# One weight transfer in each layer of a two-layer encoder divided by partitions

## The edit

In both layers the transfer of matrices m = 60 and 61 (the two w1 of expert pair 10) becomes five: four of 8 partitions each (0 to 31), then one of the other 96. Each of the five raises the slot's semaphore by 16, and the counts waited for are raised to match.

```diff
+EVEN = 6 * 10
+EVEN_ROWS = 32
+assert all((("x", EVEN), ("x", EVEN + 1)) in [keys for keys, _, _ in st] for st in STREAM)
...
 for _keys, _s in LANDINGS:
-    _count[_s] = _count.get(_s, 0) + (32 if _s == HALVES else 16)
+    _parts = 2 if _s == HALVES else 1 + EVEN_ROWS // 8 if _keys[0][1:] == ("x", EVEN) else 1
+    _count[_s] = _count.get(_s, 0) + 16 * _parts
     LANDED.update({_key: (_s, _count[_s]) for _key in _keys})
...
         if len(slots) == 2:
             s = slots[0]
             dst = ring[:, s:s + 2, :].rearrange("p s n -> p (s n)") if s < RING else arena[:, tail0:tail0 + 2 * UNIT]
-            sp.dma_start(dst, src.rearrange("p x n -> p (x n)")).then_inc(sem, 16)
+            src = src.rearrange("p x n -> p (x n)")
+            rest = 0
+            if m == EVEN:
+                rest = EVEN_ROWS
+                for p in range(0, EVEN_ROWS, 8):
+                    sp.dma_start(dst[p:p + 8], src[p:p + 8]).then_inc(sem, 16)
+            sp.dma_start(dst[rest:], src[rest:]).then_inc(sem, 16)
             return
```

## The program it belongs to

```python
def _expert_dispatch(xt, expert_id, gates, w1, w3, w2):
    ...
    def expert_block(args):
        xblk, eid = args
        hid = jax.nn.silu(xblk @ w1[eid]) * (xblk @ w3[eid])
        return hid @ w2[eid]
    ...

def reference(x, mem, ...):
    h = x
    for l in range(DEPTH):
        h = h + hybrid_mixer(rms_norm(h, g_mix[l]), w_in[l], w_out[l], ...)
        h = h + memory_cross_attention(rms_norm(h, g_ca[l]), rms_norm(mem, g_mem[l]), ...)
        h = h + hierarchical_moe(rms_norm(h, g_moe[l]), moe_wg[l], moe_bg[l], moe_we[l], moe_be[l],
                                 moe_w1[l], moe_w3[l], moe_w2[l])
    return rms_norm(h, g_final)
```

## Baseline

| | |
|---|---|
| time, median of 3 | 1467.52 us (1466.3 to 1470.7) |
| profiled execution: its time, its span | 1467.16 us, 1465.3 us |
| TensorE matmul busy | 1227.9 us (84%) |
| TensorE weight load busy | 827.5 us (56%) |
| VectorE, ScalarE busy | 419.2 us (29%), 296.2 us (20%) |
| chain that ended last | TensorE 49%, DMA 43% |
| moved | 484.93 MB, mean 331 GB/s |
| TensorE clock granted, mean | 0.92 |

### Profiler output for the unedited kernel

The page is one execution under the profiler, slowest core; times in us unless marked ns, Lnnn a source line. Parts: engine busy times, 40 slices in busy tenths (PEclk is TensorE's granted clock), DMA queues, the critical chain, the costliest instruction groups (busy, mean ns, idle before and its releaser), DMA issues.

```text
span 1465.3 us, 21416 instructions
## 1 busy us (share of the span) xinstructions
PE 1227.9 (84%) x9424; PEld 827.5 (56%) x9424; DVE 419.2 (29%) x939; ACT 296.2 (20%) x669; POOL 35.3 (2%) x43
## 2 busy tenths in 40 slices
PE   9999999999696886677789999999866767767766
PEld 7786758577563454444358785867543434434433
DVE  3676102242021121121224783124212202112122
ACT  3464102121111111001122642222111001100112
POOL 0210000000000000000000400000000000000000
PEclk9999999989898988887899999999989888988888
DMA  9433655289999999999996241874999999999996
GB/s 326 162 115 144 238 203 219 114 337 432 429 430 429 430 431 428 429 431 430 434 347 222 83 152 58 345 286 165 434 428 430 431 432 427 429 432 430 433 429 250
DMA packets 53563, 484.93 MB, mean 331 GB/s; under 512 B 13796, under 2 KB 18140, under 8 KB 37724
## 3 DMA queue, kind: packets, MB, share of 16 engines
q1 hardware_dynamic: 53180, 482.99, 79.6%
q10 hardware_dynamic: 288, 0.52, 0.1%
HBM read 481.41 MB, written 2.10 MB: 330 GB/s over the span
## 4 chain that ended last, share of the span: by engine, by line
PE 49%; DMA 43%; DVE 3%; ACT 2%; issue 2%; SPq 0%; DVEq 0%; ACTq 0%
DMA arena<-in_moe_w 25%; DMA ring<-in_moe_w 17%; PE ps L1632 10%; PE ps L1108 9%; PE ps L1474 4%; PE ps L1529 4%; PE ps L1270 4%; PE ps L2062 3%; PE ps L1650 2%; PE ps L1446 2%; PE ps L1454 2%; DMA const<-in_moe_w 2%; PE ps L1119 1%; PE ps L1837 1%; PE ps L1880 1%
## 5 line engine op out<-in xcount | busy, mean ns | idle before, releaser
L1632 PE MATMUL ps<-ring,xnT 128*32 128x256 f32 x2560 | 203.5, 468 | 116.2 <-DMA ring<-in_moe_w 106.7
L1632 PEld LDWEIGHTS ps<-ring,xnT 128*32 128x32 f32 x2560 | 109.9, 129 | 206.1 <-issue 126.0
L1632 PE MATMUL ps<-arena,xnT 128*32 128x256 f32 x1424 | 117.2, 485 | 81.5 <-DMA arena<-in_moe_w 80.5
L1108 PE MATMUL ps<-xnT,ring 128*128 128x256 f32 (+1 forms) x768 | 170.5, 381 | 1.5 <-DVE xnT L471 1.1
L1108 PEld LDWEIGHTS ps<-xnT,ring 128*128 128x128 f32 (+1 forms) x768 | 141.1, 186 | 28.4 <-issue 5.3
L1977 DVE SCALAR_TENSOR_TENSOR arena<-arena,ps 128x256 f32<-128x256 f32 x32 | 13.5, 421 | 467.1 <-ACT arena L1925 467.1
L1632 PEld LDWEIGHTS ps<-arena,xnT 128*32 128x32 f32 x1424 | 62.8, 134 | 135.0 <-DMA arena<-in_moe_w 82.7
L1925 ACT ACTIVATE arena<-ps 128x256 f32<-128x256 f32 x32 | 12.3, 384 | 557.2 <-PE ps L1632 557.2
L2062 PE MATMUL ps<-ring,arena 128*32 128x256 f32 x1696 | 100.6, 389 | 18.9 <-ACT arena L1932 11.0
L1650 PEld LDWEIGHTS ps<-arena,xn 128*128 128x128 f32 x448 | 109.5, 335 | 10.4 <-issue 10.1
L1650 PE MATMUL ps<-arena,xn 128*128 128x128 f32 x448 | 113.4, 406 | 0.0
(11 more groups left out here) (291 smaller groups left out, 1222.3 us busy)
## 6 DMA issues: line engine op xcount, KB each, us to landing
ring<-in_moe_w SPq DMA_DIRECT2D x60, 4096.0 KB, 26.3
arena<-in_moe_w SPq DMA_DIRECT2D x26, 4096.0 KB, 24.0
ring<-in_moe_w SPq DMA_DIRECT2D x13, 2048.0 KB, 14.7
ring<-in_w_in SPq DMA_DIRECT2D x10, 2048.0 KB, 9.8
ring<-in_ca_wkv SPq DMA_DIRECT2D x7, 2048.0 KB, 9.6
ring<-in_w_out SPq DMA_DIRECT2D x4, 2048.0 KB, 8.1
ring<-in_ca_wq SPq DMA_DIRECT2D x4, 2048.0 KB, 12.0
ring<-in_ca_wo SPq DMA_DIRECT2D x4, 2048.0 KB, 19.6
```

Source lines behind the costliest of these rows:

```text
L1108: ins = pe.matmul(ps[0:m, 4 + n % 2, b * T:(b + 1) * T], w[:, k, c0 + b * P:c0 + b * P + m], xnT[:, k, :], start=(k == 0), stop=(k == NK - 1))
L1632: ins = pe.matmul(out, lhs(e, k), half_of(s, k, fh), start=(k == 0), stop=(k == NK - 1))
```

## Expected

The prediction took the kernel to be bound by its DMA transfers, sixteen engines busy at 430 GB/s. Levelling the stream ends would gain 2 x 2.2 = 4.4 us, to 1463.1 us, range 1460.5 to 1471.5.

## On the chip

Slower: a run takes 2.5% more time than it did.

The changed kernel takes 1504.32 us (1503.1 to 1505.56), the kernel before 1467.05 us in the same comparison: a ratio of 1.0252, 95% interval 1.0239 to 1.0266. The profiled span grew from 1465.3 to 1501.4 us.

A forecast was written before the change was run, and what follows sets the result against it.

The forecast's parts named there:

- Each row costs 1.2 us wherever it goes, and only the number of rows on each engine counts.: Expert stream, both layers: a 32 KB row takes 1.2 us; eight engines carry 10 rows, the others 6, where each had 8.
- An engine was taken to be held up by its own rows alone.: Expert stream: moved rows were to shift only when each half of the engines ends, 2.4 us later or sooner.
- Eight engines are late at the end, and if the receiving half is the early one, each layer gains 2.2 us.: Stream ends: eight engines work 4 to 5 us longer; moving 2.4 us of rows off them ends each stream 2.2 us earlier.
- the receiving half: The eight engines, always the same, that take all rows of the four eight-partition transfers: 10 rows each where they had 8.
- instruction fetches sit on them: Possible source of the late eight engines: 94 engine-us of fetches, a third in each stream, about 4 us of lateness.
- The rival of the forecast: The receiving half is already late, so each layer ends 2.4 us later, 4.8 us in all: 1472.3 us; slower given 0.21.

## Looking back

### Why the prediction was wrong

**The cause.** The kernel takes 37 us more because all sixteen DMA engines run at half their rate while rows of the divided transfer are under way: 211 GB/s in place of 430 for 31 us in the first layer, 205 for 32 us in the second. That is 32.5 us of the 36.1 us by which the profiled span grew; the rest was not followed up. What halves the rate is which partitions of SBUF the engines write at the same time. It is shown by a kernel in which one matrix pair came in four transfers of 16 partitions with the same source rows in both layers: in the first layer, written to partitions 32, 36, ... 92 and their neighbours (step 4), it ran at 432 GB/s, in the second, written to 0, 8, ... 120 and their neighbours (step 8), at 230. With eight transfers at step 8 in both layers the first layer ran at 224, so the layer is not the reason.

The Trainium skill, SBUF — State Buffer, section "Door 1: The DMA port swizzle (why [64,N] ≈ [32,N])", has 16 DMA ports, chosen by bits 4 to 2 and bit 6 of the partition number; step 4 from 32 on reaches all of them, step 8 only eight, and partitions 0 to 63 as many as 0 to 31. Where the map gives eight ports the traces agree: 230 GB/s at step 8, and 224 with two transfers of 64 partitions. They agree less with the number of ports elsewhere. Sixteen neighbouring partitions reach four ports by the map, for which that section has about 109 GB/s; the trace has 157 to 203 in stretches of 5 us, with rows of whole transfers among them. And by an estimate from the map, 96 partitions dealt out in blocks of six neighbours would reach 13 or 14 ports, with two engines on some of them; with one transfer of 32 and one of 96 the rate was 214 all the same. So two engines on one port, with all others held up behind them, would fit the half rate better than the number of ports reached; this was not shown. How rows are dealt out is inferred from these rates in every case: no trace here names the engine of a row.

**Each row costs 1.2 us wherever it goes, and only the number of rows on each engine counts.** This is the step that failed. The forecast (1463.1 us) put the cost of a new assignment of engines to partitions at nothing. A row took about 2.5 us. With the four short transfers put into one of 32, the shares of all engines were equal again, and the kernel still took 1497.6 us (ratio 1.0208). What fits all runs is that a whole transfer of 128 partitions is dealt out so that each engine writes a group of its own, and that a division into blocks of partitions deals the rows out anew, so that engines meet. The Trainium skill, DMA: Bandwidth & Descriptors, section "The descriptor swizzle", describes this dealing for the 128-partition transfer: each engine writes one port, four neighbouring partitions and the four that lie 32 further on. No run here shows it directly.

**An engine was taken to be held up by its own rows alone.** This failed too. In the trace of the changed kernel none of the 191 rows of 32 KB that started from 574 to 604 us took under 2.0 us, and the divided pair has only 128 rows: those of the neighbouring, whole transfers were slow too. So the division of 4 MB had about 6.5 MB (211 GB/s for 31 us) moved at half the rate in each layer. That engines queue behind writes which can't drain is an explanation that fits, but it is not shown; no run here looked inside that path. The Trainium skill, DMA: Bandwidth & Descriptors, section "Back-pressure in remote DMA", says of writes between cores that a saturated SBUF port clogs the path back to the engines.

**Eight engines are late at the end, and if the receiving half is the early one, each layer gains 2.2 us.** The rows did move as this step had it, as far as the ends show; the gain did not come. Before, 16 engines were at work on the second layer's weights at 1444 us, 8 at 1447 and 1448, and the last until 1451.1, with a busy share of about one half for 4 us. After, the share fell from 0.87 to 0.19 within 4 us, with no stretch of eight engines. With one transfer of 32 and one of 96, where the shares are equal, that stretch is there again (0.51 and 0.45 for 4 us). But TensorE waits for the last engine, and in the changed kernel two engines were still at it at 1485 us and one until 1487.1. The kernel with equal shares was even 6.7 us faster than the one with the moved rows. What makes eight engines late in the kernel before was not settled; that instruction fetches sit on them was an estimate and was not tried.

**The rival of the forecast** (the receiving half is the late one, 1472.3 us) had the wrong mechanism and an eighth of the loss. Both it and the forecast knew only the moved rows, and the range, which ended at 1471.5 us, did not even take in the rival.

**How the cause was nearly missed.** One transfer with other distances in memory was slow (1498.5 us), and so was a division into 32 and 96 partitions with the old distances (1499.6 us). Both were designed on the guess that each engine owns eight neighbouring partitions. The first had most likely changed the partitions of each engine unawares: a source written in 16 groups that can't be merged into plain rows behaves as if dealt out in blocks. A plain 128-partition transfer with rows 64 KB apart ran at 424 GB/s, a grouped one with the old distance of 256 KB between its groups at 223 to 228: the distance in memory was not the matter.

### What to carry to other kernels

In a stream that runs at full DMA rate, keep a large transfer whole over all 128 partitions, with a source whose rows are evenly spaced. If it must be divided, divide it by columns (419 GB/s here) and not into blocks of neighbouring partitions (128 to 224); sixteen partitions at step 4 from 32 on ran at 432. When a busy share stays at 0.98 to 1.00 but GB/s fall by half, look at the time of one packet and at which partitions are written together. Before a division is used to level engines by 2 us, ask whether it keeps the assignment of engines to partitions.

### What was not expected of the hardware

- One divided pair of 4 MB halves the rate of all 16 engines, and of the transfers beside it, for about 31 us. The rate comes back gradually as its last rows end: rows that start at 603.3 us take 2.3 us, those from 606.3 us on 1.21, and from 606 to 616 us the rate is 424 GB/s.
- A source pattern alone, with the 128 partitions of the target unchanged, is enough: 228 GB/s with groups that don't merge, 432 with groups that do.
- Three transfers of 32 partitions behind the four short ones fell to 128 GB/s for 10 us.
